# Sample attention in two groups of four samples, the first group's softmax and value rounds moved ahead

## The chip, the cores and the metric

The kernel runs on one core of a Trainium2 chip. The engines of a core work side by side and wait for each other through semaphores: TensorE (PE, matrix products), VectorE (DVE), ScalarE (ACT), GpSimd (POOL), and SyncE (SP), which here issues most of the DMAs. The metric is the device time of one execution in microseconds (us); less is better.

## The reference, cut to what matters

One inference step of a two-layer decoder, for a prompt of 256 tokens and for 8 samples of one token each (264 columns together) that share all weights, in float32. The change touches layer 0, and in it mostly the samples' attention over 1,024 cached tokens, read through a page table of 8 pages of 128 tokens a sample:

```python
z = rmsnorm(x, norm_g) @ w_in                       # 28 column units of 128
qa, ka, va, qb, kb, vb, gb = jnp.split(z, AB_SPLITS, axis=-1)
qa, ka = rope(qa), rope(ka)
# attention, 8 heads of 64: blocks of 256 tokens; a query takes the 3 past blocks whose mean
# key has the largest product with it, and its own block
gate = jnp.einsum('bqhd,bnhd->bqhn', qc, kmean)
_, sel = lax.top_k(gate, topk)
s = jnp.einsum('bqhd,bqhjkd->bqhjk', qc, kg) * scale
p = jax.nn.softmax(s)
oa = jnp.einsum('bqhjk,bqhjkd->bqhd', p, vg)
# retention of qb, kb, vb with a state for each head, head norm, gate silu(gb)
ob = head_rmsnorm(retention(rope(qb), rope(kb) * DK_B ** -0.5, vb, s0), ret_g) * silu(gb)
x = x + concat(oa, ob) @ w_out
```

A gated convolution feed-forward, layer 1 (mLSTM) and another feed-forward follow; they are the same before and after.

## The kernel before, in words

**The projection.** 28 column units, in the order qa 0 to 3, ka 4 to 7, va 8 to 11, qb 12 to 15, kb 16 to 19, vb 20 to 23, gb 24 to 27. A weight is split into a high and a low float32r part, and a unit is 24 products of 128x128 by 128x264 (high by high, high by low, low by high: L1489 to L1491). SP loads weights two units at a time, 1 MB (`load_raw`). ACT makes the high part (`split_hi`, L592), DVE the low part (`split_lo`, L1008), three units ahead of PE. Units of qa, ka, qb and kb are turned by `rope`: ACT evicts (L650), PE permutes (L1560), DVE multiplies by sine (L1055), POOL by cosine (L476), DVE adds (L1058). The other units DVE evicts, times the row norm (L1071). `JOBS_AFTER` says after which unit PE does which small job: token-major transposes ("t") and the broadcast of a sample's query row over all partitions ("b", L1522); ACT evicts them.

**The samples' scores.** Two pages of keys of a sample are a pair (512 KB); there are 32 pairs, four a sample, in a ring of four buffers `kv`. SP loads them (`k_pages`, L317), POOL multiplies a pair by the broadcast query (`k_mult`, L465), DVE sums over each head's 64 columns into `sc_all` (`k_sum`, L1063). POOL does pair u - 8 at unit u from unit 8 on, DVE sums pair u - 10 at unit u from 10 on; what is left, 12 multiplies and 14 sums, lies between the prompt's heads.

**The prompt's heads.** PE runs a loop over eight heads, two deep: scores (`attn_s`, L1569), transposes of the softmax (`attn_p`, L1576), value products (`attn_pv`), and the same of the retention (`ret_s`, `ret_pv`). DVE does the maximum (`attn_max`, L1091 to L1095), ACT the exponential (L678), scale (L686) and evictions, DVE the retention weights (`ret_weights`, L1112). Scores have three banks of PSUM.

**The samples' softmax and values** follow for all eight samples at once: transposes of the scores (L1633), own column, ACT's copy (L734), the choice of blocks on DVE (L1143 to L1159, two reductions and some 16 tiny operations, several with a wait between them), exponentials (ACT L746, L748), norm (DVE L1170 to L1173), turn (PE L1680, L1684), copy (ACT L750), own values (`v_own`'s place, L1709), eight value rounds of 16 products each (`v_round`, L1704), with the retention state's updates (L1653, with products by POOL at L488), `ret_o` (L1663) and `ret_squares` (L1672) between them. A round takes a quarter of the pages of four samples; SP loads the values when buffers come free (`v_pair`, L337). Then come the gate and norm of the retention, the output's heads and the output projection, whose first product starts at 268.16 us.

**Order.** Each engine runs its own list in the order of its block in the code; nothing reorders it. The states of the retention are loaded by POOL at the start (L443) and stored by ACT.

## Time and profile before

| what | value |
|---|---|
| time of 3 runs, us | 926.03, 925.05, 925.23; median 925.23 |
| span of the profiled execution, us | 919.2 |
| busy PE, DVE, ACT, POOL, us | 837.7 (91%), 608.2 (66%), 424.1 (46%), 259.2 (28%) |
| mean granted clock of PE | 0.91 |
| DMA | 159.83 MB, mean 174 GB/s |
| shares of the chain that ended last | PE 80%, DVE 8%, ACT 4% |

The profiled execution's span is 6.0 us under the median time: what lies before its first and behind its last instruction. Busy shares over the whole span say little of one stage; the rows below cut it. The granted clock is the share of 2.4 GHz that PE got, so 0.50 is 1.2 GHz.

### The profile page before, as it was taken

How to read it: one execution, taken by the hardware profiler on the slowest of the kernel's cores; microseconds unless marked ns; L12 is line 12 of the kernel's file. 1: busy time of each engine (PE TensorE's matmuls, PEld its weight loads, DVE VectorE, ACT ScalarE, POOL GpSimd, SP SyncE). 2: the span in 40 equal slices, each digit the busy share in tenths (PEclk: the TensorE clock that was granted, in tenths of full speed). 3: DMA queues.
4: the chain of work that ended last, by engine and by line, in shares of the span. 5: the costliest groups of instructions: out<-in, count | busy, mean ns of one | idle time of the engine just before them, and what ended most of it. 6: DMA issues, size and time to landing. Idle time of an engine off the chain costs nothing.

```text
span 919.2 us, 16897 instructions
## 1 busy us (share of the span) xinstructions
PE 837.7 (91%) x6146; PEld 754.2 (82%) x6146; DVE 608.2 (66%) x921; ACT 424.1 (46%) x712; POOL 259.2 (28%) x226
## 2 busy tenths in 40 slices
PE   3899995987959999999999999879959999999996
PEld 2888883651549999999999999856649999999995
DVE  3678986561166988886557556464686988887542
ACT  3544323332226655555545334454335655555443
POOL 6155956730103322221100000531222322221010
PEclk9999996576769999999999999965879999999998
DMA  9946679754554555544566668203435555554631
GB/s 274 306 139 215 197 235 338 255 188 128 193 183 139 187 181 182 182 142 155 172 184 198 179 181 242 92 24 92 138 117 179 165 182 180 180 157 142 184 103 48
DMA packets 153637, 159.83 MB, mean 174 GB/s; under 512 B 10768, under 2 KB 135324, under 8 KB 153566
## 3 DMA queue, kind: packets, MB, share of 16 engines
q1 hardware_dynamic: 144976, 152.13, 52.8%
q10 hardware_dynamic: 7742, 5.30, 1.9%
q0 software_dynamic: 864, 1.68, 0.7%
q8 instruction: 34, 0.56, 0.2%
q14 instruction: 21, 0.17, 0.1%
HBM read 150.76 MB, written 8.50 MB: 173 GB/s over the span
## 4 chain that ended last, share of the span: by engine, by line
PE 80%; DVE 8%; ACT 4%; SPq 3%; issue 3%; DMA 2%; POOL 0%; ACTq 0%; DVEq 0%
PE bank L1489 22%; PE bank L1490 21%; PE bank L1491 21%; PE bank L1704 2%; DMA w_raw<-in_ab_w_in 2%; DVE w_lo L1008 1%; PE bank L1882 1%; PE bank L1835 1%; PE bank L1663 1%; DVE sc_all L1063 1%; ACT w_hi L592 1%; SPq L317 1%; SPq L337 1%; PE bank L1857 1%; PE bank L1846 1%
## 5 line engine op out<-in xcount | busy, mean ns | idle before, releaser
L1008 DVE TENSOR_TENSOR w_lo<-w_raw,w_hi 128x1024 fp32r<-128x1024 f32 (+2 forms) x230 | 296.6, 1292 | 91.8 <-ACT w_hi L592 91.5
L592 ACT ACTIVATE w_hi<-w_raw 128x1024 fp32r<-128x1024 f32 (+2 forms) x230 | 227.8, 992 | 260.9 <-PE bank L1491 253.3
L1489 PE MATMUL bank<-actB_hi,w_hi 128*128 128x264 f32 x704 | 200.1, 284 | 0.0
L1490 PE MATMUL bank<-actB_lo,w_hi 128*128 128x264 f32 x704 | 199.5, 283 | 0.0
L1491 PE MATMUL bank<-actB_hi,w_lo 128*128 128x264 f32 x704 | 199.3, 283 | 0.0
L1489 PE MATMUL bank<-actA_hi,w_hi 128*128 128x264 f32 x624 | 183.9, 295 | 9.5 <-DVE w_lo L1008 6.6
L1490 PE MATMUL bank<-actA_lo,w_hi 128*128 128x264 f32 x624 | 179.1, 287 | 0.0
L1491 PE MATMUL bank<-actA_hi,w_lo 128*128 128x264 f32 x624 | 178.8, 287 | 0.0
L1489 PEld LDWEIGHTS bank<-actA_hi,w_hi 128*128 128x128 f32 x624 | 120.0, 192 | 17.2 <-issue 13.4
L1490 PEld LDWEIGHTS bank<-actB_lo,w_hi 128*128 128x128 f32 x704 | 132.6, 188 | 0.1
L1489 PEld LDWEIGHTS bank<-actB_hi,w_hi 128*128 128x128 f32 x704 | 132.6, 188 | 0.1
L1491 PEld LDWEIGHTS bank<-actB_hi,w_lo 128*128 128x128 f32 x704 | 132.0, 187 | 0.0
L1490 PEld LDWEIGHTS bank<-actA_lo,w_hi 128*128 128x128 f32 x624 | 120.0, 192 | 0.3
L1491 PEld LDWEIGHTS bank<-actA_hi,w_lo 128*128 128x128 f32 x624 | 119.3, 191 | 0.0
L1490 PE MATMUL bank<-hff_lo,w_hi 128*128 128x264 f32 x352 | 100.1, 284 | 0.0
L1491 PE MATMUL bank<-hff_hi,w_lo 128*128 128x264 f32 x352 | 100.0, 284 | 0.0
L1489 PE MATMUL bank<-hff_hi,w_hi 128*128 128x264 f32 x352 | 100.0, 284 | 0.0
L514 POOL TENSOR_TENSOR ffg<-ffg,fft 128x264 f32<-128x264 f32 x44 | 56.5, 1284 | 113.4 <-ACT fft L797 110.2
L465 POOL TENSOR_TENSOR kv<-kv,sq 128x1024 f32<-128x1024 f32 x32 | 80.7, 2531 | 25.4 <-DMA kv<-in_cache_k 25.4
L457 POOL TENSOR_TENSOR sq<-sq 128x264 f32<-128x264 f32 x28 | 27.3, 974 | 186.3 <-ACT sq L601 185.6
L1491 PEld LDWEIGHTS bank<-hff_hi,w_lo 128*128 128x128 f32 x352 | 66.4, 189 | 0.0
L1489 PEld LDWEIGHTS bank<-hff_hi,w_hi 128*128 128x128 f32 x352 | 66.2, 188 | 0.0
(341 smaller groups left out, 1141.6 us busy)
## 6 DMA issues: line engine op xcount, KB each, us to landing
w_raw<-in_ffn_w SPq DMA_DIRECT2D x44, 1024.0 KB, 5.3
kv<-in_cache_k SPq DMA_DIRECT2D x64, 256.0 KB, 4.2
w_raw<-in_c_w_in SPq DMA_DIRECT2D x16, 1024.0 KB, 5.6
w_raw<-in_ab_w_in SPq DMA_DIRECT2D x14, 1024.0 KB, 7.1
w_raw<-in_ffn_w SPq DMA_DIRECT2D x16, 768.0 KB, 4.4
w_raw<-in_ffn_w SPq DMA_DIRECT2D x16, 640.0 KB, 4.1
w_raw<-in_cache_v SPq DMA_DIRECT2D x24, 256.0 KB, 4.8
v_far<-in_cache_v SPq DMA_DIRECT2D x16, 256.0 KB, 4.8
```

The costliest lines, as they stand in the source:

```text
L317: sp.dma_start(kv[j % 4][:, t, :], cache[0, bass.ds(row, 1)].rearrange("o p h d -> p (o h d)")).then_inc(sem(f"kv_landed{j % 4}"), 16)
L337: sp.dma_start(v_home[n][s][:, t, :], cache_v[0, bass.ds(row, 1)].rearrange("o p h d -> p (o h d)")).then_inc(v_landed(n, s)[0], 16)
L457: G.tensor_tensor(sq[:, 0, :], sq[:, 0, :], sq[:, k, :], ALU.add).then_inc(sem("sq_added"), 1)
L465: G.tensor_tensor(kv[j % 4][:], kv[j % 4][:], qb[b % 4].unsqueeze(1).to_broadcast([P, 2, 512]), ALU.mult).then_inc(sem("k_mult"), 1)
L514: G.tensor_tensor(ffg[s][:], ffg[s][:], fft[s][:], ALU.mult).then_inc(sem("gated"), 1)
L592: A(whi[u % RING][:, 0:nk, :], raw[u // 2 % RING][:, 0:nk, first_col(u):first_col(u) + P], ACT.Copy).then_inc(sem("hi_ready"), 1)
L1008: V.tensor_tensor(wlo[u % RING][:, 0:nk, :], raw[u // 2 % RING][:, 0:nk, first_col(u):first_col(u) + P], whi[u % RING][:, 0:nk, :].bitcast ...
L1063: V.tensor_reduce(sc_all[:, 2 * (j % 4):2 * (j % 4) + 2, j // 4, :], kv[j % 4][:].rearrange("p t (h d) -> p t h d", h=H), AX, ALU.add).the ...
L1489: M(bank[b][:, 0:T], hi[:, k, :], src[0][:, k0 + k, :], start=first and k == 0, stop=False)
L1490: M(bank[b][:, 0:T], hi[:, k, :], src[1][:, k0 + k, :], start=False, stop=False)
L1491: ins = M(bank[b][:, 0:T], lo[:, k, :], src[0][:, k0 + k, :], start=False, stop=last and k == nk - 1)
L1704: ins = M(v_out(g, s), pts[:, page, 8 * b:8 * b + 8], v_home[n][s][:, t, :], start=False, stop=page == NPAGE - 1)
```

## The change

- The order of the small jobs is new, with the query broadcasts from after unit 6 to after unit 26. A broadcast is now one float32r product: the eight query rows are split into high rows (ACT) and low rows (DVE, at unit 6) in `q2`, and `pick3` selects and adds them.
- The key buffers are six instead of four. At unit u, from 7 on, POOL multiplies pairs K_FROM[u] to K_FROM[u+1] - 1 and DVE sums those of the unit before, so 25 sums lie in the projection and 7 in heads 0 to 3. SP loads pairs between the weight loads by K_LOADED.
- ACT evicts all 28 units, unscaled. The row norm is applied to va and vb in the evictions of their token-major jobs (with `rcol`, made by three tiny products at unit 4), to gb by a new POOL multiply of 128x1056.
- Choice, exponentials and norm of samples 0 to 3 (group 0) stand inside the projection: transposes after unit 23, own column after 24, copy on ACT at 24, choice on DVE at 25, exponentials on ACT at 26 and so ahead of the eviction of unit 27, norm on DVE at 27; the turn on PE after the scores of heads 0 and 1.
- In the head loop, own values of group 0 come after iteration 1 and rounds 0 to 3 after iterations 2, 4, 6 and 8. Scores have two banks, not three. Group 1's transposes come after iteration 7, its choice on DVE after the last `attn_norm` and ahead of the last two `ret_weights`.
- Behind the heads are left: state updates, group 1's turn and own values, rounds 4 to 7.
- The states are loaded by SP after the last key sum, and the new states stored by SP after the last output weights. Homes of values and some semaphores' counts change with it.

The diff, cut to its core:

```diff
-JOBS_AFTER = {5: [("t", "qa", 2)], 6: [("b", 0)], 7: [("b", 1)], 8: [("b", 2)], 9: [("b", 3)],
-              10: [("t", "ka", 0), ("t", "ka", 1), ("t", "ka", 2)], 13: [("b", 4)],
-              14: [("t", "va", 0), ("t", "va", 1), ("t", "va", 2)], 16: [("b", 5)], 19: [("b", 6)],
-              21: [("t", "kb", 0), ("t", "kb", 1), ("t", "kb", 2)], 22: [("b", 7)],
-              25: [("t", "vb", 0), ("t", "vb", 1), ("t", "vb", 2)]}
+JOBS_AFTER = {5: [("t", "qa", 2)], 6: [("b", 0)], 8: [("b", 1)], 10: [("t", "ka", 0), ("t", "ka", 1), ("t", "ka", 2)],
+              11: [("b", 2)], 13: [("t", "va", 0), ("t", "va", 1), ("t", "va", 2)], 15: [("b", 3)], 18: [("b", 4)],
+              21: [("t", "kb", 0), ("t", "kb", 1), ("t", "kb", 2), ("b", 5)], 24: [("b", 6)],
+              25: [("t", "vb", 0), ("t", "vb", 1), ("t", "vb", 2)], 26: [("b", 7)]}
 JOBS = [j for u in sorted(JOBS_AFTER) for j in JOBS_AFTER[u]]
+KRING = 6
+ST_BANK = ((4, 5), (4, 2))
+K_FROM = [0] * 7 + [0, 1, 2, 4, 5, 7, 8, 9, 10, 11, 12, 13, 14, 15, 16, 18, 19, 21, 22, 24, 25, 27]
+K_LOADED = {4: 6, 9: 8, 10: 11, 11: 14, 12: 16, 13: 18}
...
+                for j in range(loaded, K_LOADED.get(n, loaded)):
+                    k_pages(j)
+                loaded = K_LOADED.get(n, loaded)
+            for r in range(4):
+                for j in range(loaded, loaded + 3):
+                    k_pages(j)
+                loaded += 3
+                for s in range(2 * (r % 2), 2 * (r % 2) + 2):
+                    v_pair(r // 2, s, ("lo_ready", 22 + 2 * r))
+            for j in range(loaded, 32):
+                k_pages(j)
             for s in range(4):
-                v_pair(2, s, ("k_reduced", 29 + s))
+                v_pair(2, s, ("mm_done", 25 + s))
+            for s in range(4):
+                v_pair(3, s)
...
+            sp.wait_ge(sem("k_reduced"), 32)
+            for b in range(NB):
+                sp.dma_start(s0[:, :, b, :], state_ret[0, b].rearrange("(c q) d e -> (q d) c e", q=2)
+                             ).then_inc(sem("s0_landed"), 16)
+            for s in range(4):
+                v_pair(5, s)
             out0_raw(0, 2)
             out0_raw(1, 4)
             for s in range(4):
-                v_pair(7, s, ("v_used", 5 + s))
+                v_pair(6, s, ("v_used", 5 + s))
             for s in range(4):
-                v_pair(6, s, ("v_used", 9 + s))
-            out0_raw(2, 30)
-            out0_raw(3, 32)
+                v_pair(7, s, ("v_used", 21 + s))
+            out0_raw(2, 26)
+            out0_raw(3, 28)
+            sp.wait_ge(sem("s_new"), 4)
+            for b in range(NB):
+                sp.dma_start(ret_sample[0, b].rearrange("(c q) d e -> (q d) c e", q=2), s0[:, :, b, :]).then_inc(sem("s0_landed"), 16)
...
-                if u >= 8:
-                    k_mult(u - 8)
-            for j in range(20, 32):
+                for j in range(K_FROM[u], K_FROM[u + 1]):
+                    k_mult(j)
+            for j in range(K_FROM[28], 32):
                 k_mult(j)
+            pool.wait_ge(sem("evac"), 28)
+            G.tensor_tensor(z0[:, 24:28, :], z0[:, 24:28, :], rstd[:].unsqueeze(1).to_broadcast([P, 4, T]), ALU.mult
+                            ).then_inc(sem("mix_gated"), 1)
...
+                    if name == "qa":
+                        act.wait_ge(sem("pool_set"), 2)
+                        A(q2[0:NB, :], bank[6 + n % 2][0:NB, :], ACT.Copy).then_inc(sem("rows_hi"), 1)
...
+            def samp_rows(g):
+                if g == 1:
+                    act.wait_ge(sem("k_mult"), 32)
+                for t in range(2):
+                    act.wait_ge(sem("samp_st"), 2 * g + t + 1)
+                    A(prow[g][:, 512 * t:512 * t + 512], bank[ST_BANK[g][t]][0:32, :], ACT.Copy).then_inc(sem("samp_rows"), 1)
+            def samp_exp(g):
+                act.wait_ge(sem("samp_bias"), g + 1)
+                for n in range(NBLK):
+                    blk = prow[g][:, MOBA_BLOCK * n:MOBA_BLOCK * n + MOBA_BLOCK]
+                    A(blk, blk, ACT.Exp, bias=sm[0:32, 24 + n:25 + n],
+                      accum_out=sm[0:32, 32 + n:33 + n]).then_inc(sem("samp_exp"), 1)
+                A(sm[0:32, 36:37], sm[0:32, 68:69], ACT.Exp, bias=sm[0:32, 28:29]).then_inc(sem("samp_exp"), 1)
...
             for u in range(28):
-                if u in ROPED:
-                    act.wait_ge(sem("mm_done"), u + 1)
-                    A(z0[:, u, :], bank[u % RING][:, 0:T], ACT.Copy, scale=DA ** -0.5 if u < 4 or u >= 16 else 1.0
-                      ).then_inc(sem("roped_raw"), 1)
+                act.wait_ge(sem("mm_done"), u + 1)
+                A(z0[:, u, :], bank[u % RING][:, 0:T], ACT.Copy, scale=DA ** -0.5 if u < 4 or 16 <= u < 20 else 1.0
...
+                if u == 24:
+                    samp_rows(0)
+                if u == 26:
+                    samp_exp(0)
...
+                if h == 0:
+                    samp_pt_out(0)
                 if h >= 1:
                     attn_scale(h - 1)
                 if h >= 2:
                     attn_pt(h - 2)
-                if h >= 4 and h % 2 == 0:
-                    attn_out((h - 4) // 2)
-                    ob_out((h - 4) // 2)
                 if h >= 1:
                     ret_mask(h - 1)
+                if h >= 3 and h % 2:
+                    attn_out((h - 3) // 2)
+                if h >= 4 and h % 2 == 0:
+                    ob_out((h - 4) // 2)
+                if h == 7:
+                    samp_rows(1)
...
+            def samp_choose(g):
+                dve.wait_ge(sem("samp_rows"), 2 * g + 2)
+                blocks = prow[g].rearrange("p (n k) -> p n k", n=NBLK)
+                gate = sm[0:32, 12:16]
+                V.tensor_reduce(sm[0:32, 16:20], blocks, AX, ALU.max)
+                step(V.tensor_reduce(gate, blocks, AX, ALU.add))
+                if g == 0:
+                    dve.wait_ge(sem("own_s"), 1)
+                    V.tensor_copy(sm[0:32, 78:80], bank[4][0:32, 0:2]).then_inc(sem("own_diag"), 1)
+                    dve.wait_ge(sem("own_diag"), 2)
+                V.tensor_copy(sm[0:32, 68:69], sm[0:32, 78 + g:79 + g])
+                for n in range(NBLK):
+                    if n:
+                        V.tensor_scalar(sm[0:32, 40 + 4 * n:40 + 5 * n], gate[:, 0:n], gate[:, n:n + 1], None, ALU.is_ge)
+                    last = V.tensor_scalar(sm[0:32, 40 + 5 * n:44 + 4 * n], gate[:, n:NBLK], gate[:, n:n + 1], None, ALU.is_gt)
+                step(last)
...
+                V.tensor_scalar(sm[0:32, 24:28], sm[0:32, 60:64], sm[0:32, 28:29], None, ALU.add).then_inc(sem("samp_bias"), 1)
...
+            def samp_norm(g):
+                dve.wait_ge(sem("samp_exp"), 5 * g + 5)
+                step(V.tensor_reduce(sm[0:32, 37:38], sm[0:32, 32:37], AX, ALU.add))
+                step(V.reciprocal(sm[0:32, 38:39], sm[0:32, 37:38]))
+                V.tensor_scalar(sm[0:32, 39:40], sm[0:32, 36:37], sm[0:32, 38:39], None, ALU.mult).then_inc(sem("samp_p"), 1)
+                V.tensor_scalar(prow[g], prow[g], sm[0:32, 38:39], None, ALU.mult).then_inc(sem("samp_p"), 1)
...
+                if u == 6:
+                    dve.wait_ge(sem("rows_hi"), 1)
+                    dve.wait_ge(sem("jobs_out"), 1)
+                    V.tensor_tensor(q2[32:32 + NB, :], tks["qa"][:], q2[0:NB, :].bitcast(F32), ALU.subtract).then_inc(sem("rows_lo"), 1)
+                if u == 12:
+                    own_scores()
+                if u == 25:
+                    samp_choose(0)
+                if u == 27:
+                    samp_norm(0)
...
+                if h < 4:
+                    k_sum(25 + 2 * h)
                 if h >= 2:
                     ret_weights(h - 2)
-                if h >= 1:
-                    k_sum(17 + 2 * h)
+                if h >= 3 and h % 2:
+                    attn_lo((h - 3) // 2)
+                if h < 3:
+                    k_sum(26 + 2 * h)
...
             attn_norm(H - 1)
+            samp_choose(1)
             ret_weights(H - 2)
...
+                    pe.wait_ge(sem("rows_lo"), 1)
+                    pe.wait_ge(sem("param_out"), 7)
+                    M(b[:, :], pick3[:, what[1]:what[1] + 1].to_broadcast([64, P]), q2[:], start=True, stop=True
...
+                if u == 23:
+                    samp_st(0)
+                if u == 24:
+                    own_column()
...
+            pe.wait_ge(sem("jobs_out"), len(JOBS))
+            attn_s(0)
+            attn_s(1)
+            samp_turn(0)
+            for h in range(1, H + 1):
+                if h >= 3:
+                    ret_pv(h - 3)
+                attn_p(h - 1)
+                if h + 1 < H:
+                    attn_s(h + 1)
+                if h >= 2:
+                    attn_pv(h - 2)
+                ret_s(h - 1)
+                if h == 1:
+                    v_own(0)
+                if h % 2 == 0:
+                    v_round(h // 2 - 1)
+                if h == 7:
+                    samp_st(1)
+            attn_pv(H - 1)
+            ret_pv(H - 2)
+            ret_pv(H - 1)
             ret_state()
+            pe.wait_ge(sem("attn_lo"), 4)
+            pe.wait_ge(sem("ob_prompt"), 4)
             for h in range(4):
                 state_update(h)
+            samp_turn(1)
+            for h in range(4, 8):
+                state_update(h)
+            v_own(1)
+            v_round(4)
+            for q in range(2):
+                for c in range(4):
+                    ret_o(q, c)
+            v_round(5)
+            for c in range(4):
+                ret_squares(c)
+            v_round(6)
+            v_round(7)
```

## Rows read from the trace of the kernel before

**Rows 1.** Windows by stretch: start:end, length, busy us (count) by engine, PEclk, DMA share, GB/s.
```profile
92.00:116.10 24.10, 22.26 (x159) 19.64 (x158) 23.75 (x24) 9.59 (x14) 23.07 (x11) 1.00 0.62 197
116.10:138.30 22.20, 21.67 (x170) 20.10 (x170) 17.96 (x17) 5.95 (x9) 11.78 (x5) 1.00 0.76 240
138.30:145.90 7.60, 1.64 (x15) 1.14 (x13) 6.11 (x13) 2.83 (x11) 3.05 (x2) 0.82 1.05 403
145.90:192.80 46.90, 39.36 (x142) 27.96 (x142) 27.02 (x48) 17.50 (x56) 32.43 (x15) 0.54 0.81 274
197.20:212.00 14.80, 7.97 (x61) 4.50 (x61) 11.22 (x26) 5.00 (x15) 4.12 (x4) 0.75 0.11 36
212.00:247.50 35.50, 34.22 (x248) 13.03 (x248) 1.87 (x4) 4.63 (x4) 4.46 (x3) 0.67 0.68 208
247.50:268.16 20.66, 9.17 (x60) 5.70 (x57) 13.44 (x22) 7.73 (x11) 0.00 (x0) 0.70 0.48 152
```

**Rows 2.** Timeline of the start (start, length, engine, line), and DMA from 12 to 18.
```profile
18.05 1.06 ACT L592 ACTIVATE w_hi<-w_raw 128x1024 fp32r<-128x1024 f32 x1 [5.52 <-DMA w_raw<-in_ab_w_in]
...
DMA packets 1092, 1.59 MB, mean 265 GB/s; under 512 B 158, under 2 KB 870, under 8 KB 1092
```

**Rows 3.** Lines by shape: ns min/median/max, first and last start in us.
```profile
L465 POOL TENSOR_TENSOR kv<-kv,sq x32: 2340/2382/3388, 58.5 to 184.0; 128x1024 f32<-128x1024 f32 x32
...
L1008 DVE TENSOR_TENSOR w_lo<-w_raw,w_hi x8: 1210/1212/1773, 32.6 to 54.1; 128x1024 fp32r<-128x1024 f32 x8
...
L1008 DVE TENSOR_TENSOR w_lo<-w_raw,w_hi x5: 2249/2277/2282, 94.3 to 111.2; 128x1024 fp32r<-128x1024 f32 x5
...
L1063 DVE TENSOR_REDUCE sc_all<-kv x32: 1200/1208/1221, 71.6 to 186.9; 128x16 f32<-128x1024 f32 x32
```

**Rows 4.** Timeline in the projection: POOL's first key multiplies, one of DVE's rope adds.
```profile
58.49 11.76 POOL L465 TENSOR_TENSOR kv<-kv,sq 128x1024 f32<-128x1024 f32 x4
79.24 0.76 POOL L476 TENSOR_TENSOR rmk<-z,cst 128x264 f32<-128x264 f32 x1 [8.99 <-ACT z L650]
...
114.18 1.80 DVE L1058 TENSOR_TENSOR z<-smx,rmk 128x264 f32<-128x264 f32 x1
```

**Rows 5.** Timeline of the choice of blocks, on DVE beside POOL.
```profile
198.99 1.21 DVE L1143 TENSOR_REDUCE sm<-sq 64x4 f32<-64x1024 f32 x1 [0.40 <-ACT sq L734]
...
201.82 0.21 DVE L1150 TENSOR_SCALAR sm<-sm 64x2 f32<-64x2 f32 x1
201.87 2.06 POOL L488 TENSOR_TENSOR sq<-cst,tks_vb 8x512 f32<-8x512 f32 x2 [13.43 <-PE bank L1653]
201.95 1.00 DVE L1151 TENSOR_SCALAR sm<-sm 64x2 f32<-64x2 f32 x1
...
205.84 0.61 DVE L1159 TENSOR_SCALAR sm<-sm 64x4 f32<-64x4 f32 x1
```

**Rows 6.** Timeline of head 0's softmax: first operation, a small one behind it, the transposes.
```profile
140.18 0.55 DVE L1091 TENSOR_TENSOR smx<-bank,cst 128x384 f32<-128x384 f32 x1
...
141.29 0.67 DVE L1080 TENSOR_TENSOR rst<-tks_qa,tks_ka 8x512 f32<-8x512 f32 x1
...
145.88 0.88 PE L1576 MATMUL bank<-cst,smx 128*128 128x128 f32 x3 [5.96 <-ACT smx L686]
```

**Rows 7.** Windows of two iterations of the head loop, columns as in group 1.
```profile
160.46:167.39 6.93, 6.93 (x23) 4.88 (x24) 3.55 (x9) 2.68 (x9) 3.83 (x2) 0.50 0.60 187
182.48:187.49 5.01, 3.76 (x20) 2.84 (x20) 4.98 (x10) 2.90 (x10) 4.93 (x4) 0.83 0.73 222
```

**Rows 8.** Timeline of PE: score transposes, own values, two value rounds.
```profile
197.16 1.06 PE L1633 MATMUL bank<-cst,sc_all 128*64 128x128 f32 x8
...
212.03 3.60 PE L1709 MATMUL bank<-tks_va,dgp 8*8 8x512 f32 x16 [0.78 <-ACT pts L750]
...
223.86 3.60 PE L1704 MATMUL bank<-w_raw,pts 128*8 128x512 f32 x16
...
251.23 1.90 PE L1704 MATMUL bank<-w_raw,pts 128*8 128x512 f32 x16
```

More of the change, by code:

```diff
@@ L637, in evict_jobs @@
                     act.wait_ge(sem("jobs_in"), n + 1)
[L638 to L645 removed]
+                    what, name, *half = JOBS[n]
```

408 lines of the change are left out of this document (172 added, 236 removed).

## The prediction

> **What bounds the kernel now.** All times are from one profiled execution, span 919.2 us; the median of the runs is 925.23, so 6.0 us lie outside the span. I make the sum in the span and add the same 6.0. I read the page's 40 slices first: TensorE (PE) is below 9 tenths in only two places, at the start and between about 130 and 270 us, and the change touches nothing later. So I cut the span into stretches there [rows 1]. The reader is to see which engine fills each. From 92.0 to 116.1 VectorE (DVE) works 23.75 of 24.10 us and GpSimd (POOL) 23.07: these two bound the projection. From 116.1 to 138.3 it is PE, 21.67 of 22.20. From 138.3 to 145.9 PE works 1.64 of 7.60: it waits for head 0's softmax. In the heads, 145.9 to 192.8, PE is busy 39.36 of 46.90, but at a mean granted clock of 0.54. From 197.2 to 212.0 PE works 7.97 of 14.80 and the chain sample scores, choice, exp, turn goes over DVE and ScalarE (ACT). From 212.0 to 247.5 PE is full again, with value rounds and states. The last 20.66 us before the output projection is the mix, which the change doesn't shorten.
>
> The change takes work out of the fifth and sixth stretch and puts it into the second to fourth. What matters is whether there is room.
>
> **Start.** The eight state loads (4 x 64 float32 in 128 partitions each, 1.05 MB in all) leave POOL's list at the start. The first weight split starts at 18.05, after 5.52 us of waiting for its load, and the DMA moved 265 GB/s ahead of it [rows 2]. If about 0.75 MB of the state went ahead of the first weights, the split comes 0.75/0.265 = 2.8 us earlier; ends 0 (the weights had their share) and 4.0 (all of it was in front). Against it, the query rows must now be split before the first broadcast: an ACT copy, a DVE subtraction of 8x512 (as the 0.67 of row L1080) and the waits between, behind the rope of unit 5. I take 1.9; ends 0.7 and 3. The three row-to-column matmuls at unit 4 and their copy I take at 0.5 (ends 0 and 1). So the first key multiply, at 58.49 before [rows 4], starts at about 58 again.
>
> **Projection.** A key multiply on POOL takes 2.34 [rows 3]. The low-part split on DVE takes 1.21 alone but 2.28 where POOL multiplies, and the rope's add of only 264 columns took 1.80 at 114.18 [rows 3, 4]: in such a place each waits for the other's whole instruction. So a roped unit with one pair costs a fixed time, (111.2 - 94.3)/4 = 4.2 us [rows 3], and units 12 to 19 still carry one pair each. The extra pairs go to units 7 to 11, where POOL was idle 8.99 us in one piece ahead of 79.24 [rows 4]: 16 us of multiplies stand where 12 stood. I leave rope(19) at about 115, one us early at most. Evictions that move from DVE to ACT cost nothing here: ACT works 9.59 of 24.10 [rows 1]. Deeper key buffers help only where POOL waits for keys. It hardly does before 116, with 23.07 busy of 24.10 [rows 1].
>
> Behind it, PE needs its 21.7 us plus half of the score transposes (8 take 1.06 [rows 8], so 4 of half size near 1) and a tiny product: the last unit ends at 139 to 140 against 138.3. ACT's copy of the scores at unit 24 waits for those transposes, with unit 25's eviction and the next split behind it; they wait for key sum 15 only, which is done by then, so I cost it at nothing (up to 2 us if PE reaches unit 24 ahead of the keys).
>
> **The first choice.** It sits on DVE behind key sum 20. By the list K_FROM 15 pairs are multiplied when unit 19's rope is done, so seven are left to number 21, with four more splits: 115 + 7 x 2.34 + 4 x 1.21 + 1.2 = 137.4. The choice before took from 198.99 to 206.45, 7.46 us, with four tiny operations that took 0.61 to about 1.0 us, the first and the last of them in the rows, while POOL multiplied 8x512, two in 2.06 [rows 5]. Alone, one took 0.21 at 201.82. So some 2.8 us were such waits and an unblocked choice takes about 4.6. Now POOL runs pairs 22 to 26 beside it at 2.34 each, and the same tiny operations stand against them: three or four hits, 3 x 2.34 = 7 to 4 x 2.34 = 9.4 us more. The choice ends at 149; bounds 142 (no hit: keys are late, POOL idle) and 151.
>
> From there: ACT's exponentials, which stand **ahead of the eviction of unit 27** and so ahead of attn_s(1), which takes that bank, and of everything else on ACT; on DVE key sums 22 and 23 (1.20 each), the norm, key sum 24, and only then head 0's attn_max. From attn_max (140.18) to the transposes of head 0 (145.88) it took 5.7 before [rows 6], and key sum 25 now lies in that too. So from the end of the choice to those transposes: three sums, 3.6, and 1.5 of waiting for the exponentials and the norm (ends 0.5 and 2.5), 5.7, and 1.2 again: 12.0. **149 + 12.0 = 161.0, against 145.88: +15.1**. With no hit it is 154, +8.
>
> **Heads.** PE gains three value rounds (the fourth stands behind iteration 8), each 1.90 at full clock to 3.60 at half [rows 8], half of the own-value product (3.60 in all, 1.8) and four transposes (1.1). Before, an iteration at granted clock 0.50 took 6.93 with PE full; one at 0.83 took 5.01 with PE at 3.76 [rows 7]. Bounds: all iterations like the faster one, 8 x 5.01 and one us more, 41 for the stretch; rounds at 3.60 that fill half of the idle, 57. I take each round at the mean of its two prices, 2.75, and let them fill all of the idle, 46.9 - 39.4 = 7.5: 46.9 + 1.8 + 1.1 + 3 x 2.75 - 7.5 = 50.5, ending at 211.5: **+3.6** on top. Two score banks in place of three cost nothing here as long as the softmax is a whole head ahead; if not, it is part of the 57.
>
> The Trainium skill (TensorE: Matmul & The Clock Gate, Part 1) has the clock throttled by default and released by sustained activity. By that rule filling PE's gaps with value rounds would give the full clock and rival B's time. The trace does not agree without more: the iteration from 160.46 was 100% busy and stood at 0.50 [rows 7].
>
> **Behind the heads.** From 192.8 to ret_squares at 247.5 it was 54.7. Out go the wait for the softmax, 14.80 - 7.97 = 6.8 of idle [rows 1], of which about 1 stays for the second turn; the eight-page transposes 1.1; half of v_own 1.8; rounds 0 to 2, between 3 x 2.75 and 3 x 3.60, for which I take 9.8 [rows 8]. In come the wait of ret_s(7)'s mask for the second choice, which DVE does first (4.6 unblocked, 4 seen by PE), and 2 for a clock that falls in it. 54.7 - 5.8 - 1.1 - 1.8 - 9.8 + 6 = 42.2; I take 44.5, since the state updates wait for POOL's products (two in 2.06 [rows 5]) and the state load now comes late: **-10.2**. That load, 1.05 MB or 4 us at 265 GB/s, now stands on SP's queue ahead of round 5's values, which are wanted some 30 us later, and the store of the new state ahead of the feed-forward weights, with the whole output projection for cover; each costs 4 us if that cover is gone. The new POOL multiply of the gate units, 128x1056, lies after the key multiplies with nothing behind it but the gate itself, wanted in the tail. The tail (20.7) and the 919.2 - 268.2 = 651 us behind it stay.
>
> Sum: 15.1 + 3.6 - 10.2 = +8.5 on 919.2, with the 6.0: **933.7 us**.
>
> **Rivals.** (A) Forecast: the first softmax does not fit into the projection and stalls the heads; the half of the chain that it saves later is smaller. 928 to 938, chance 0.49.
> (B) Other side, faster: in the heads PE is granted 2.4 GHz because the rounds fill its gaps. The stretch takes 41 in place of 50.5 (-9.5), the part behind it 3 less: 921; with a choice that is not hit, 7 less, 914. For it: the two stretches at a granted clock of 1.00 [rows 1] were the ones with PE over 0.92 busy. Against it: rows 7. It decides from a stretch of about 45 us. Chance 0.26.
> By the Trainium skill's page named above, B would be the likely case; the row at 0.50 is why I give it half of A's chance.
> (C) The choice is not hit, because POOL waits for keys at that moment (DMA share was 0.76 there, and it moves values too), with the heads as in A: 933.7 - 7 = 926 to 927, no change. 0.12.
> (D) All of it goes wrong: hits, keys late, heads at 57: 933.7 + 6.3 + 2 = 942. 0.13.
> That the change doesn't do what it says, a first softmax that is not inside the projection, is A itself.
>
> **The numbers.** The range leaves out the best end of B and the worst of D: 914.5 to 943. A by itself is 928 to 938. A measurement of this kernel can tell about 0.2%, 1.9 us. Slower: A, D and a little of C, 0.61. Same: most of C, 0.11. Faster: B and a little of C, 0.28.
>
> **What would show it.** The first choice's tiny operations at 1 to 2.3 us beside a key multiply, and its end near 149; PE idle over 15 us between the last unit and head 0's transposes; in the heads a granted clock near 0.6 and rounds of 1.9 to 3.6. B shows as a granted clock over 0.9 between head 0's and head 7's transposes; C as a choice of under 6 us. I would be wrong in the largest term if DVE reaches the choice well before 137, for the seven pairs' time is the forecast's weakest link: it supposes that POOL and DVE go on excluding each other through units 20 to 24.

## The result and the profile after

| | before | changed |
|---|---|---|
| runs at first, us | 925.14 median of 4 (922.81 to 926.03) | 943.43 median of 4 (930.21, 941.44, 945.43, 950.00) |
| second comparison, us | 927.72 median of 7 (924.86 to 935.50) | 943.69 median of 4 (943.12 to 949.95) |
| ratio, 95% interval | | 1.012 (1.006 to 1.018), then 1.018 (1.011 to 1.025) |
| profiled execution, span | 919.2 | 928.4 |
| output projection starts at | 268.16 | 290.87 |

The change made the kernel slower, by 1.2 to 1.8%. The forecast was 933.7 us. The first ratio is that of the runs at 930.21 and 941.44 alone, since the comparison takes the two longer ones for disturbed. The profiled execution, 930.21 us with a span of 928.4, is one of the two shortest among the nine executions of this kernel that are shown here.

Every execution whose span is on record takes about 1.8 us more than it. So of the 6.0 us that stand between span and median in the part on the kernel before, only 1.8 lie outside the span; its traced execution was simply shorter than the median.

Why the profiled execution is short is seen if the span is cut at the start of the output projection. Up to there the changed kernel is 290.87 - 268.16 = 22.7 us late; from there on, where both run the same instructions, it takes 637.5 against 651.0. The whole of that gain lies in one place, layer 1's head loop. The window of that loop in the kernel before (start:end, length, busy us and count for PE, PEld, DVE, ACT, POOL, granted clock, DMA share, GB/s):

```profile
597.30:684.30 87.00, 72.72 (x306) 49.98 (x306) 56.69 (x84) 38.48 (x83) 22.61 (x11) 0.68 0.33 98
```

The same in the changed kernel:

```profile
619.20:691.90 72.70, 58.95 (x305) 41.11 (x305) 56.36 (x84) 38.15 (x83) 22.63 (x11) 0.80 0.41 117
```

And in the changed kernel run once more with nothing edited (r2, below):

```profile
619.80:706.60 86.80, 72.71 (x305) 50.00 (x305) 56.61 (x84) 38.44 (x83) 22.64 (x11) 0.66 0.35 98
```

The same 305 products take 72.7 us at a mean granted clock of 0.80 or 86.8 at 0.66, in one and the same kernel. So the 14 us that the 928.4 are shorter can't be put down to the change. I therefore judge each kernel below by when its output projection starts, and each stage by itself. One limit stays: the kernel before was traced once, in an execution of about 921.0 us (919.2 and 1.8), shorter than all but one of its 24 timed ones. Where the others lose their time no trace shows, so the 22.7 us may be some us too many; the medians of the second comparison differ by 16.0. The stages after, by the same marks as [rows 1] (last rope to head 0's scores, to head 0's transposes, to head 7's transposes, to the squares, to the output projection):

```profile
132.24:159.21 26.97, 25.33 (x183) 22.70 (x184) 25.64 (x21) 10.32 (x18) 22.11 (x9) 0.92 0.69 234
159.21:173.53 14.32, 3.80 (x19) 2.49 (x19) 13.31 (x27) 5.60 (x22) 5.08 (x3) 0.67 0.75 239
173.53:227.17 53.64, 47.35 (x210) 26.48 (x210) 17.32 (x39) 19.25 (x60) 11.96 (x7) 0.67 0.85 276
227.17:270.30 43.13, 37.30 (x273) 19.42 (x274) 10.33 (x32) 9.81 (x20) 8.53 (x7) 0.72 0.07 22
270.30:290.87 20.57, 10.97 (x60) 5.68 (x56) 13.43 (x22) 7.73 (x11) 0.00 (x0) 0.74 0.97 286
```

In the kernel before, the same five stretches took 22.4, 7.5, 46.9, 54.7 and 20.6 us, and the last rope was done at 115.98. So the changed kernel loses 16.3 us up to the last rope, 4.6 to head 0's scores, 6.8 ahead of head 0's transposes and 6.7 in the heads; it gains 11.6 behind them; sum 22.8, the 22.7 but for rounding. The 4.6 come with PE at a granted clock of 0.92 where it had 1.00, and with 13 more products; no run separates the two.

The largest loss is the first. PE waits 9.57 us for DVE's last rope where it waited 1.87 before (PE's timeline, what ended the wait in brackets):

```profile
132.38 1.94 PE L1572 MATMUL bank<-cst,z 128*128 128x128 f32 x8 [9.57 <-DVE z L1081]
```

The same in the kernel before:

```profile
116.13 1.06 PE L1532 MATMUL bank<-cst,z 128*128 128x128 f32 x8 [1.87 <-DVE z L1058]
```

The first key multiply is already 4.1 us late (62.55 against 58.49). Behind it DVE got further behind in two steps. The first is own_scores, which now stands at unit 12 amid key multiplies; three operations that were outside the projection took 82.13 to 88.03 (DVE's timeline):

```profile
82.13 2.86 DVE L1092 TENSOR_TENSOR rst<-tks_qa,tks_ka 8x512 f32<-8x512 f32 x1
85.03 0.67 DVE L1093 TENSOR_REDUCE sm<-rst 8x8 f32<-8x512 f32 x1
85.74 2.29 DVE L1094 TENSOR_TENSOR dgs<-cst,sm 8x64 f32<-8x64 f32 x1
```

The first of them took 0.67 in [rows 6], where no multiply ran. The second step is a rhythm. POOL's timeline of the changed kernel:

```profile
99.20 0.75 POOL L474 TENSOR_TENSOR rmk<-z,cst 128x264 f32<-128x264 f32 x1 [2.04 <-DVE z L1081]
99.92 2.39 POOL L463 TENSOR_TENSOR kv<-kv,sq 128x1024 f32<-128x1024 f32 x1
104.34 0.76 POOL L474 TENSOR_TENSOR rmk<-z,cst 128x264 f32<-128x264 f32 x1 [2.04 <-DVE z L1081]
```

One roped unit takes 104.34 - 99.20 = 5.14 us, not the 4.2 of [rows 3]: POOL now stands still for 2.04 us until DVE has added the rope two units back, and only then starts the multiply that DVE's next split will wait for. That split takes 3.28 us, where splits took 1.21 without a multiply beside them [rows 3]:

```profile
100.11 3.28 DVE L1031 TENSOR_TENSOR w_lo<-w_raw,w_hi 128x1024 fp32r<-128x1024 f32 x1
```

The first choice met key multiplies, and four of its tiny operations took over 2 us, as the forecast had it (POOL's timeline, then DVE's):

```profile
145.80 14.36 POOL L463 TENSOR_TENSOR kv<-kv,sq 128x1024 f32<-128x1024 f32 x6 [4.66 <-DMA kv<-in_cache_k]
...
148.12 1.21 DVE L1102 TENSOR_REDUCE sm<-z 32x4 f32<-32x1024 f32 x1 [0.93 <-ACT z L662]
...
150.74 2.12 DVE L1112 TENSOR_SCALAR sm<-sm 32x4 f32<-32x4 f32 x1
...
152.90 2.46 DVE L1112 TENSOR_SCALAR sm<-sm 32x3 f32<-32x3 f32 x1
...
155.41 2.43 DVE L1112 TENSOR_SCALAR sm<-sm 32x2 f32<-32x2 f32 x1
157.76 2.42 DVE L1111 TENSOR_SCALAR sm<-sm 32x3 f32<-32x3 f32 x1
...
161.25 0.22 DVE L1119 TENSOR_SCALAR sm<-sm 32x4 f32<-32x4 f32 x1
```

### The profile page after: what moved, and what is told of

It reads as the page before. It is cut to its first block, busy times and chain, and to the rows that moved or that the text cites. A ratio compares the mean times of both kernels' runs of the same rounds, so it can differ in the third digit from the quotient of the medians.

```text
span 928.4 us, 16971 instructions
## 1 busy us (share of the span) xinstructions
PE 832.7 (90%) x6164; PEld 750.9 (81%) x6164; DVE 624.6 (67%) x932; ACT 432.5 (47%) x738; POOL 257.0 (28%) x220
## 3 DMA queue, kind: packets, MB, share of 16 engines
q10 hardware_dynamic: 3518, 4.25, 1.5%
## 4 chain that ended last, share of the span: by engine, by line
PE 77%; DVE 12%; ACT 3%; issue 3%; POOL 3%; DMA 2%; ACTq 0%; SPq 0%; DVEq 0%; POOLq 0%
PE bank L1528 20%; PE bank L1529 20%; PE bank L1530 20%; DVE w_lo L1031 3%; POOL kv L463 2%; PE bank L1626 2%; DVE sc_all L1086 2%; DMA w_raw<-in_ab_w_in 2%; PE bank L1740 1%; PE bank L1953 1%; PE bank L1906 1%; PE bank L1685 1%; PE bank L1730 1%; DVE sm L1112 1%; PE bank L1539 1%
## 5 line engine op out<-in xcount | busy, mean ns | idle before, releaser
L1031 DVE TENSOR_TENSOR w_lo<-w_raw,w_hi 128x1024 fp32r<-128x1024 f32 (+2 forms) x230 | 300.2, 1308 | 86.8 <-ACT w_hi L593 86.5
L1528 PE MATMUL bank<-actA_hi,w_hi 128*128 128x264 f32 x624 | 186.2, 298 | 7.6 <-DVE w_lo L1031 4.7
L1529 PE MATMUL bank<-actA_lo,w_hi 128*128 128x264 f32 x624 | 181.1, 290 | 0.0
L1530 PE MATMUL bank<-actA_hi,w_lo 128*128 128x264 f32 x624 | 180.8, 290 | 0.0
L1530 PEld LDWEIGHTS bank<-actB_hi,w_lo 128*128 128x128 f32 x704 | 132.0, 187 | 0.0
L1528 PEld LDWEIGHTS bank<-actA_hi,w_hi 128*128 128x128 f32 x624 | 122.1, 196 | 11.2 <-issue 7.3
L1529 PEld LDWEIGHTS bank<-actA_lo,w_hi 128*128 128x128 f32 x624 | 122.0, 196 | 0.3
L1530 PEld LDWEIGHTS bank<-actA_hi,w_lo 128*128 128x128 f32 x624 | 121.3, 194 | 0.0
L463 POOL TENSOR_TENSOR kv<-kv,sq 128x1024 f32<-128x1024 f32 x32 | 86.2, 2712 | 16.4 <-DMA kv<-in_cache_k 16.2
L1529 PEld LDWEIGHTS bank<-hff_lo,w_hi 128*128 128x128 f32 x352 | 66.1, 188 | 0.0
```

What stands on the lines that cost most here:

```text
L463: G.tensor_tensor(kv[j % KRING][:], kv[j % KRING][:], qb[b % 4].unsqueeze(1).to_broadcast([P, 2, 512]), ALU.mult).then_inc(sem("k_mult"), 1)
L1031: V.tensor_tensor(wlo[u % RING][:, 0:nk, :], raw[u // 2 % RING][:, 0:nk, first_col(u):first_col(u) + P], whi[u % RING][:, 0:nk, :].bitcast ...
L1528: M(bank[b][:, 0:T], hi[:, k, :], src[0][:, k0 + k, :], start=first and k == 0, stop=False)
L1529: M(bank[b][:, 0:T], hi[:, k, :], src[1][:, k0 + k, :], start=False, stop=False)
L1530: ins = M(bank[b][:, 0:T], lo[:, k, :], src[0][:, k0 + k, :], start=False, stop=last and k == nk - 1)
```

## The experiments

Theory one, as the first profile suggested it: the loss lies ahead of head 0, in operations on DVE that wait for key multiplies (own scores, ropes, choice), and in the wait ahead of the first query broadcast; the moved value rounds themselves pay. Rivals: the extra key pairs as such, the eviction of unit 27, or rounds that fill nothing. The marks of all kernels, in us, and the whole time (in brackets that of the kernel before on the same chip; e1 to e7, e9 and r1 are one execution each, beside one or a few of before):

| kernel | first key multiply | last rope done | head 0's scores | its transposes | head 7's transposes | squares | output projection | whole time |
|---|---|---|---|---|---|---|---|---|
| before | 58.5 | 116.0 | 138.4 | 145.9 | 192.8 | 247.5 | 268.2 | 925.1 |
| changed | 62.6 | 132.2 | 159.2 | 173.5 | 227.2 | 270.3 | 290.9 | 943.4 (925.1) |
| r1, same | 62.4 | 132.0 | 158.7 | 172.8 | 226.4 | 269.5 | 290.1 | 929.4 (935.4) |
| r2, same | 58.9 | 128.5 | 154.8 | 169.8 | 222.4 | 269.1 | 290.8 | 943.7 (927.7) |
| e1 own scores late | 62.2 | 120.3 | 147.6 | 163.0 | 215.9 | 259.6 | 281.3 | 935.6 (932.0) |
| e2 choice clear | 61.4 | 131.0 | 158.7 | 168.8 | 222.0 | 271.4 | 293.1 | 947.3 (932.0) |
| e3 no wait | 59.2 | 128.7 | 158.7 | 170.2 | 223.1 | 269.7 | 291.5 | 945.8 (932.0) |
| e4 exp later | 62.5 | 132.1 | 158.9 | 173.5 | 226.7 | 270.2 | 292.1 | 944.6 (932.0) |
| e5 rounds behind | 61.8 | 131.3 | 159.1 | 168.7 | 220.1 | 275.2 | 297.0 | 951.2 (935.4) |
| e9 e1, e2 and no wait | 60.5 | 118.6 | 146.4 | 161.4 | 215.1 | 263.1 | 284.5 | 938.5 (927.7) |
| e6 choice in heads | 59.8 | 118.0 | 143.8 | 154.3 | 207.1 | 253.3 | 274.0 | 933.8 (935.4) |
| e7 and tail | 59.9 | 118.0 | 143.8 | 154.4 | 207.2 | 252.6 | 271.5 | 924.5 (935.4) |
| e8 and own scores early | 59.9 | 118.0 | 143.7 | 148.9 | 201.1 | 240.6 | 259.7 | 899.3 (927.7) |

**e1: own scores later.**

```diff
-                if u == 12:
+                if u == 21:
                     own_scores()
```

> The changed kernel with one edit: the sample's own scores (three small VectorE operations) stand at unit 21 instead of unit 12, behind the last rope. Theory one: in the changed kernel these three, 5.8 us beside key multiplies at 82 to 88 us, put VectorE a unit behind, and from there VectorE and GpSimd lock into a cycle of 5.14 us a roped unit instead of 4.23. Then the kb transposes start at about 120 instead of 132.4 and GpSimd doesn't wait for a rope's add in units 14 to 19. Rival: the extra key pairs of units 7 to 11 cause the slow cycle by themselves; then it stays at 5.1 us and the kb transposes move by no more than the 5 us that the three operations took.

Theory one. The last rope is done 11.9 us earlier, twice what the three operations took, and POOL no longer waits for DVE:

```profile
104.02 1.75 POOL L474 TENSOR_TENSOR rmk<-z,cst 128x264 f32<-128x264 f32 x1
105.71 2.59 POOL L463 TENSOR_TENSOR kv<-kv,sq 128x1024 f32<-128x1024 f32 x1
108.27 1.73 POOL L474 TENSOR_TENSOR rmk<-z,cst 128x264 f32<-128x264 f32 x1
```

A unit is 4.25 us again, with the same instructions and the same extra pairs in units 7 to 11. So these pairs are not what costs. The output projection starts 9.5 us earlier, the largest effect of one edit to the change.

The table shows the same in every trace. With own scores at unit 12 (the changed kernel three times, e2 to e5) the last rope is done 69.5 to 69.7 us behind the first key multiply; with own scores later (e1, e6 to e9) it is 58.1; in the kernel before it was 57.5. So the 16.3 us of the first loss are 11.6 for own scores, 4.1 for the late first multiply, which comes through in full, and 0.6 for all the rest, the extra pairs among it.

**e2: no key multiply beside the choice.**

```diff
+                if j == 22:
+                    pool.wait_ge(sem("samp_bias"), 1)
```

> The changed kernel with one edit: GpSimd begins key multiply 22 only when the first choice of blocks is done. Theory one: the choice took 13.4 us because four of its tiny operations each waited for a whole key multiply (2.1 to 2.5 us). Without multiplies beside it, it takes 4.6 us, and head 0's transposes come 5 to 6 us earlier, at about 168 instead of 173.5, since the key sums 22 to 24 then wait for their multiplies. Rival: the tiny operations are slow for another reason (waits among themselves on 32 partitions); then the choice stays over 10 us and head 0 comes later than 173.5.

The choice took 4.8 us, 147.59 to 152.35, and the operations that had taken over 2 us took 0.2:

```profile
150.21 0.21 DVE L1114 TENSOR_SCALAR sm<-sm 32x4 f32<-32x4 f32 x1
150.34 0.20 DVE L1113 TENSOR_SCALAR sm<-sm 32x1 f32<-32x1 f32 x1
150.46 0.21 DVE L1114 TENSOR_SCALAR sm<-sm 32x3 f32<-32x3 f32 x1
```

Head 0 came at 168.8 as expected. So the multiplies beside the choice were what made it long. But the output projection starts no earlier, at 293.1: the heads took 53.2 us, as in the changed kernel, and then the part behind them took 49.4 us at a granted clock of 0.61, against 43.1 at 0.72. The 4.7 us were given back, most of them there, and 2.2 more; whether the edit lowered that clock is not shown, since r2, with nothing edited, had 46.7 us at 0.66 there.

**e3: no wait ahead of the first broadcast.** PE broadcasts the float32 rows in two passes.

```diff
-                    pe.wait_ge(sem("rows_lo"), 1)
-                    pe.wait_ge(sem("param_out"), 7)
-                    M(b[:, :], pick3[:, what[1]:what[1] + 1].to_broadcast([64, P]), q2[:], start=True, stop=True
+                    pe.wait_ge(sem("jobs_out"), 1)
+                    M(b[:, :], eye8[:, what[1]:what[1] + 1].to_broadcast([NB, P]), tks["qa"][:], start=True, stop=True
```

> The changed kernel with one edit: the query broadcasts read the float32 rows again, in two passes, and so don't wait for the high and low rows made at unit 6. Theory one: that wait left TensorE idle 1.9 us ahead of the first broadcast and cost unit 7 its clock, together 2.7 us of the 4.1 by which the first key multiply is late. It starts at about 59.9 instead of 62.55. Rival: unit 7 is late because of its weights; then the first key multiply stays at 62 or later, and the two-pass broadcasts cost 0.6 us each on top.

The first multiply came at 59.2, which looks like theory one. But r2, with nothing edited, shows 58.9, so that mark alone decides nothing. The time from ACT's eviction of unit 6 to that of unit 7 does: it is 4.60 us in the kernel before and in e3, 7.27 and 7.46 in the changed kernel and r1, 5.94 in r2. The wait itself is 1.9 us in all three traces of the changed kernel. So it costs unit 7 about 1.3 us, and 1.3 to 1.5 more where the clock is lower behind it: the mean granted clock from 49 to 62 us is 0.87 in the changed kernel and r1 and 1.00 in r2. r2 was early for another reason besides: from 30 to 36 us its clock was 1.00 where the changed kernel's was 0.72, and unit 1 was evicted 2.3 us earlier. The output projection did not move in e3.

**e4: exponentials behind the eviction of unit 27.**

```diff
-                if u == 26:
+                if u == 27:
                     samp_exp(0)
```

> The changed kernel with one edit: on ScalarE the first group's exponentials stand behind the eviction of unit 27 instead of ahead of it. Theory one: the eviction was not what head 0 waited for, VectorE was (key sums, norm and head 0's maximum stand behind the choice and the exponentials): head 0's transposes stay within 1 us of 173.5, though the scores of head 1 start some 4 us earlier. Rival: the eviction of unit 27 held head 0 up; then its transposes come 2 to 4 us earlier.

Head 1's scores came right behind head 0's, at 159.45, and head 0's transposes at 173.50 against 173.53: theory one. The order on ACT that I had put in bold costs nothing; DVE's own list does.

**e5: the rounds behind the heads.**

```diff
-                if h == 1:
-                    v_own(0)
-                if h % 2 == 0:
-                    v_round(h // 2 - 1)
                 if h == 7:
                     samp_st(1)
             attn_pv(H - 1)
             ret_pv(H - 2)
             ret_pv(H - 1)
+            v_own(0)
+            for n in range(4):
+                v_round(n)
```

> The changed kernel with one edit: the first group's own values and its four value rounds stand behind the head loop, no longer between the heads. Theory one: in the loop they fill about half of their own time into waits for the softmax. The heads (transposes of head 0 to those of head 7) fall from 53.6 us to 44 to 47, the part behind them up to the squares grows from 43.1 to 54 to 56, and the output projection starts 2 to 5 us later than 290.9. Rival: they fill nothing, TensorE being the bound of the loop anyway; then the two changes cancel within 1 us, and moving the rounds was worth nothing.

The direction is that of theory one, the sizes are not. The part behind the heads grew to 55.1 us, as expected. The heads fell only to 51.4, and their granted clock was 0.51 in place of 0.67. The output projection started 6.1 us later, just beyond the 2 to 5. It would have been later still, but the choice, with nothing edited ahead of it, took 7.9 us with two operations blocked, and head 0's transposes came 4.8 us earlier. Heads and what follows took 106.5 against 96.8 with the rounds in the loop (r2: 99.3), so there the rounds' place is worth 7 to 10 us:

```profile
168.68:220.09 51.41, 45.63 (x153) 32.07 (x154) 18.22 (x40) 19.38 (x60) 13.68 (x7) 0.51 0.69 225
220.09:275.21 55.12, 50.00 (x330) 25.16 (x330) 10.32 (x32) 9.81 (x20) 8.57 (x7) 0.62 0.24 79
```

**r1 and r2: the changed kernel again.**

> The changed kernel once more, nothing edited. In its first profiled execution the part from the output projection on took 637.5 us; in the kernel before it took 651.0 with the same instructions, and in four edited kernels 650.7 to 652.5. Theory one: that is the clock granted in layer 1's head stage, not the change: this time the part takes 650 to 653 and the span is about 942, with the output projection starting at 290 to 292 as before. Rival: the change gives the rest 13 us (its weights are there sooner); then the part takes 637 to 640 again and the span is about 928.

> The changed kernel, nothing edited, timed in rounds against the kernel before. Its stages up to the output projection ended 22 to 23 us later than before's in both looks, and layer 1's head stage took 73 us there against 87 in the kernel before. Theory one: that stage takes one of a few values from execution to execution, in either kernel; then these runs spread over some 929 to 950, and those of the kernel before over some 12 us too. Rival: the changed kernel always has the short stage; then its runs lie within 1% of 929.

In r1 the part from the output projection on took 637.5, against theory one and as its rival had it; in r2 it took 650.7, so that rival falls too, and seven of the nine executions lie between 941 and 950. So the short stage is not the rule of this kernel, as far as whole times tell, and r1 alone would have misled. Of r2's theories neither came true as it stands: its four runs spread over 6.8 us and none is near 929, those of the kernel before over 10.6. The marks up to the squares agree within 5 us, the start of the output projection within 0.8.

**e9: the waits taken away, the place kept.** The edits of e1 and e2, and the first broadcast alone from the float32 rows.

> The changed kernel with the edits of e1 and e2 together and the first broadcast of e6 (own scores at unit 21, key multiply 22 held until the first choice is done, first query broadcast without the wait); the first group's choice, exponentials and norm stay in the projection. Theory one: the losses were the three waits, not the place: kb transposes at 118, a choice of 4.8 us that is done by 145, head 0's transposes at 152 to 156 against 154.3 in e6, heads 53, output projection at 270 to 275 like e6. Rival: the place itself costs, because norm, key sums and exponentials still stand ahead of head 0's maximum; then head 0's transposes come at 159 or later and the output projection starts at 278 or later.

The rival. Choice and ropes were as fast as hoped (the choice was done at 145.0, ahead of the last unit), but head 0's transposes came 15.0 us behind its scores. Between them DVE had the norm and key sums that now came late, each waiting 1.1 to 1.4 us for its multiply. Holding the multiplies back only moved the wait from the choice to the sums behind it.

**e6: the choice in the head loop.** Own scores after head 0's maximum, choice after attn_norm(0), key multiply 27 held until then, exponentials on ACT at head 2, norm at head 3, turn after iteration 3, own values after 4, rounds 0 to 3 after 5 to 8; first broadcast as in e9. The core on DVE:

```diff
+                if h == 0:
+                    own_scores()
                 if h >= 1:
                     attn_norm(h - 1)
+                if h == 1:
+                    samp_choose(0)
+                if h == 3:
+                    samp_norm(0)
```

> The changed kernel with the first group's choice, exponentials and turn moved out of the projection into heads 1 to 3, its own values behind head 4 and its rounds 0 to 3 behind iterations 5 to 8; own scores at head 0, key multiply 27 held until the choice is done, and the first query broadcast without the wait for the split rows. Theory one: what the first softmax cost stood in the projection and ahead of head 0: kb transposes at about 118, last unit at 143 to 144, head 0's transposes 7.5 to 9 us behind that at 151 to 153, heads 53 to 55, behind them 43 to 45, output projection at 270 to 274. Rival: 4.6 us of choice on VectorE between the heads hold up the loop as much as they did ahead of it; then the heads take 58 or more and the output projection starts at 276 or later.

Theory one, 274.0 us, at the edge of what it allowed. Head 0's transposes come 10.4 us behind its scores, 1.4 more than the 9 expected at most (own scores and two key sums stood ahead of head 1's maximum), and the part behind the heads took 46.2, not 43 to 45.

**e7: the tail.** Round 5 ahead of ret_o, and the splits of the first output weights ahead of the wait for it:

```diff
+            for n in range(LOOK):
+                split_lo(U_OUT0 + n)
             dve.wait_ge(sem("ret_o"), 2)
```

> The kernel of e6 with three more edits behind the heads: value round 5 ahead of ret_o, so that the key buffers that it uses are free for round 7 some 10 us earlier, and ScalarE's and VectorE's splits of the first output weights ahead of ret_o's result instead of behind the mix. Theory one: the 4 to 6 us for which round 7 waited, and the 3.5 us of splits ahead of the samples' output, both lay on the path; the tail falls from 21.8 to 17 to 18.5 us while the part ahead of it grows by the round's 3.4: the output projection starts 1 to 2 us earlier than in e6. Rival: round 7's values still come late since their loads only start when round 5 is done; then the tail stays above 20 and the start is later than in e6.

The tail, from the squares to the output projection, took 18.9 us against 20.6 in e6 (the 21.8 of the expectation is e1's), and the output projection starts 2.5 us earlier than in e6, at 271.5. The expected growth of the part ahead of the tail did not come: with the round in it, it took 45.4 us against 46.2, at a granted clock of 0.70 against 0.67. So the gain is a little more than the 1 to 2 us expected; how much of it is the clock's is not shown.

**e8: three moves on DVE.**

```diff
+                if u == 24:
+                    own_scores()
...
+HEAD_SUMS = ((), (), (25, 26), (27, 28), (29, 30), (31,), (), ())
...
+            ret_weights(H - 2)
             samp_choose(1)
-            ret_weights(H - 2)
```

> The kernel of e7 with three small moves on VectorE: the own scores from head 0 back to unit 24, where VectorE waits 1.1 us ahead of every key sum; key sums 25 and 26 from ahead of head 1's maximum to head 2; the second choice behind ret_weights(6) instead of ahead of it. Theory one: those were what head 0's and head 7's chains waited for; head 0's transposes come 4 to 5 us earlier than in e7 (at 149 to 150), the wait ahead of ret_s(7) falls from 2.7 us to under 1, and the output projection starts at 264 to 266, before the 268.2 of the kernel before: 0.2 to 0.5% faster than it. Rival: the own scores at unit 24 are blocked by key multiplies and delay the splits of the last units, or the loop, being bound by TensorE at half clock, gives the 4 us back; then the start stays at 269 or later and the kernel is no faster than the one before.

The version that beats both: 899.34 us median of 6 (898.54 to 916.00) against 927.69 of 11 (919.86 to 933.57), ratio 0.969 (0.964 to 0.975). Its stages, from the last rope on:

```profile
117.95:143.65 25.70, 25.22 (x180) 22.68 (x180) 23.86 (x18) 10.32 (x18) 25.70 (x10) 0.91 0.70 226
143.65:148.85 5.20, 1.68 (x14) 1.26 (x13) 4.88 (x10) 3.09 (x12) 4.33 (x2) 0.79 0.76 261
148.85:201.11 52.26, 48.56 (x220) 29.63 (x220) 26.06 (x64) 21.90 (x70) 16.05 (x8) 0.63 0.82 262
201.11:240.58 39.47, 33.02 (x273) 17.60 (x273) 13.18 (x34) 12.10 (x24) 7.13 (x7) 0.76 0.50 171
240.58:259.65 19.07, 11.59 (x57) 6.79 (x57) 10.03 (x19) 5.19 (x8) 1.42 (x1) 0.68 0.63 179
```

Head 0's transposes come 5.2 us behind its scores, against 7.5 in the kernel before and 10.6 in e7. Behind the heads it takes 39.5 us against 45.4 in e7, where ret_s(7) had waited for DVE, behind the second choice (PE's timeline of e7):

```profile
211.16 0.70 PE L1707 MATMUL bank<-z 64*128 64x256 f32 x2 [2.66 <-DVE rmk L1176]
```

In e8 that wait is gone. The output projection starts at 259.7, well ahead of the 264 to 266 expected. The start of head 0 is as expected; what the expectation did not have is the rest of the stage behind the heads, where the granted clock was 0.76 against 0.70. Whether the moves raised it is not shown.

Against the traced execution of the kernel before, 268.16 - 259.65 = 8.5 us of the gain lie ahead of the output projection, and 13.3 behind it, where layer 1's head loop took 72.9 us in this profile, as in the changed kernel's first. Five of the six runs lie within 1.2 us of each other, which fits a short loop in all five. Why this kernel mostly has the short loop isn't settled, so of the 3.1% only the 8.5 us, 0.9%, are traced to the edits; the medians differ by 6.5 us more than the two traces do, for the reason given at the start.

## Why the prediction was right, and where it was off

Slower was right. That the time was near is luck. The first ratio, 1.012, makes 936 us of the 925.14, close to 933.7, because it contains the 930.21 us with the short loop; the second, 1.018, makes 942; and the median of the first four runs, 943.4, lies 0.4 us outside the range, which ends at 943. The steps put the output projection at 268.2 + 8.5 = 276.7, and it started at 290.9. No step had foreseen the 14 us that layer 1 can give back.

| step | forecast | measured |
|---|---|---|
| first split earlier | 2.8 | 2.2 (15.90 against 18.05) |
| first key multiply at | 58 | 62.6; 58.9 in r2 |
| a roped unit | 4.2 | 5.14 |
| last rope done | 115 | 132.2 |
| last unit ends | 139 to 140 | 159 |
| the choice takes, hits | 11.6 to 14, three or four | 13.4, four |
| choice to head 0's transposes | 12.0 | 12.1 |
| heads | 50.5 | 53.6 |
| behind the heads | 44.5 | 43.1 |
| tail | 20.7 | 20.6 |

The step that failed is "Projection": "a roped unit with one pair costs a fixed time" and "I leave rope(19) at about 115". It is wrong in two ways. It left out a moved step, own_scores, whose three DVE operations the change sets at unit 12; e1 shows that alone to be worth 11.9 us at the last rope. And 4.2 us was no fixed time but one of two rhythms that the same instructions can take. It also left POOL's burst behind the last cosine out: with no rope to wait for, it ran its multiplies back to back from 120.48, and the last two rope adds took 2.12 and 2.11 us each. The choice began 10.7 us later than the forecast's 137.4 and took 1.8 more than its 11.6. Behind it the 12.0 us to head 0's transposes were right, the heads took 3.1 us more than forecast, and the stage behind them 1.4 less; together the 14.2 us between 276.7 and 290.9.

At the start the forecast had no term for the clock. The first split came 2.15 us earlier, but from 30 to 36 us PE's granted clock was 0.72 where it had been 1.00, and unit 1 was evicted 0.6 us later than before; in r2, at 1.00 there, 1.8 us earlier. That and the clock of unit 7 (e3) make the 62.6 of the first key multiply instead of about 58; r2's 58.9 is close to the forecast.

Three readings in the prediction were wrong besides. It took 0.2% for what a measurement of this kernel can tell, and nine executions of one kernel spread over 20 us. Its case for rival B, that the stretches at a clock of 1.00 were the ones with PE over 0.92 busy, passes over a row beside them: from 212.0 to 247.5 PE was busy 34.22 of 35.50 us at 0.67 [rows 1]. And it set seven multiplies at 2.34 us each, 16 us, against four that had taken 11.76; they took 21.9, which cost little (0.6 us at most, under e1).

Of the rivals, B fell: the heads' granted clock was 0.67, not over 0.9. The Trainium skill (TensorE: Matmul & The Clock Gate, Part 1) has sustained activity release the clock. The traces agree in part: with the rounds in the loop the clock was 0.67, without them 0.51 (e5); but PE was busy 88% of the time in the one and 89% in the other, and neither got the full clock. C fell narrowly: POOL did wait for keys, 4.66 us, but that wait ended at 145.80, 2.3 us ahead of the choice, and six multiplies then ran back to back beside it. In e1 POOL waited for keys during the choice, two operations were blocked in place of four, and the choice took 9.0 us. D was the nearer case in size, by another way than it said: the hits came, the heads stayed under 57, and the projection, which D left alone, lost what D had put elsewhere.

That the exponentials stand "ahead of the eviction of unit 27", in bold in the forecast, cost nothing (e4). The 12.0 us were right because DVE's list is that long: 12.1 in the changed kernel, r1, r2, e3 and e4, though the choice ended between 157.7 and 161.5.

## What to carry to other kernels

When two engines exclude each other operation by operation, price a moved operation not by its own time but by what it does to the order in which they take turns: three small ones shifted a steady cycle from 4.2 to 5.1 us a unit, and moving them away gave twice their time back. Count every operation that the diff moves, the small ones too, with its place in its engine's list. And where a stage's length depends on a granted clock, compare kernels at a mark ahead of it; a whole time, or one profile, can hide 14 us.

## What the runs showed of the hardware that I had not expected

- One loop of 305 products took 72.7 us at a mean granted clock of 0.80, 86.8 to 87.0 at 0.65 to 0.68 (the kernel before, r2 and seven edited kernels), and 91.9 at 0.63 (e6). The changed kernel had the first twice and the second once; e8 had 72.8 at 0.80.
- Nothing else in its stream being different, a wait of 1.9 us on PE ahead of unit 7 was followed by a mean granted clock (49 to 62 us) of 0.87 in two executions and of 1.00 in a third.
- Of the choice's tiny DVE operations beside a key multiply some were blocked for about its whole length (2.46 us for 32 x 3 elements) and the next one took 0.21. Four of the list took over 1 us in the first trace, r1, e3 and e4, five in r2, two in e1 and e5, and not the same ones each time.
- A gain ahead of the heads was given back behind them: r2 came to head 0's transposes 3.8 us before the first trace and to the output projection at the same time; the stage behind the heads ran at 0.66 in place of 0.72 and took 46.7 us in place of 43.1.
